# State-space copies through device memory in 512-byte pieces, and the place of one input product in the first tile

### Which function is being tuned?

```python
y_a = gmlp_mixer(u_a, v_a, ...)        # gelu(u) * (W_s layer_norm(gelu(v)) + b) in blocks of 128 rows
y_b = s5_mixer(x_b, ...)               # complex diagonal state space: 32 groups of 16 channels, 64 states
                                       # y = gelu(y); y * sigmoid(y @ w_glu + b_glu)
merged = sigmoid(g_a) * (y_a @ w_branch_a) + sigmoid(g_b) * (y_b @ w_branch_b)
x = x + merged @ w_out
h2 = rms_norm(x)
x = x + (silu(h2 @ w_ffn_gate) * (h2 @ w_ffn_up)) @ w_ffn_down
return rms_norm(x)
```

### What does the change do?

The two transfers with short pieces get 512-byte pieces: in the tile `XT` that ScalarE fills, and in the tile `yT` that it reads, the order of the 512 columns on a partition becomes step, column block, chunk instead of column block, step, chunk. The write to `xt_d` and the read from `y_d` then move, for each partition and step, four blocks of 64 bfloat16 that lie side by side on both sides, where before each block of 64 was a piece of its own. The bytes are the same, and ScalarE's instructions are the same in number and size with other strides. The read from `xt_d` and the write to `y_d` stay.

In tile 0 alone the product `xB` of tile 1 moves from ahead of the output projection to behind its last part; its weights are loaded behind both halves of `w_out`, and ScalarE copies its result out behind the second transposes instead of ahead of the second norm.

```diff
@@ -36,6 +36,8 @@
 Y_AFTER = (9, 13, 17, 21)
 
 
+OUT_FIRST = (("wo", 0), ("wo", 1), ("wo", 2), ("n", 0), ("wo", 3), ("n", 1), ("xB", 0), ("n", 2), ("v", 0), ("n", 3),
+             ("v", 1), ("v", 2), ("v", 3))
 OUT_ORDER = (("xB", 0), ("wo", 0), ("wo", 1), ("wo", 2), ("n", 0), ("wo", 3), ("n", 1), ("v", 0), ("n", 2), ("v", 1),
              ("n", 3), ("v", 2), ("v", 3))
 
@@ -437,15 +439,15 @@
         for m in range(8):
             count_bank(("mA", tt, m), V_mA, 8 * tt + m + 1)
             count_bank(("mB", tt, m), V_mB, 8 * tt + m + 1)
+        if 0 < tt < LAST:
+            count_load(("wB", tt + 1), E_x, 4 * (NTILES + tt + 1) + 4)
+        for h in range(2):
+            count_load(("wo", tt, h), E_wo, 8 * tt + 6 + h + 1)
         if tt == 0:
-            count_load(("wo", tt, 0), E_wo, 8 * tt + 7)
-        if tt < LAST:
             count_load(("wB", tt + 1), E_x, 4 * (NTILES + tt + 1) + 4)
-        for h in range(0 if tt else 1, 2):
-            count_load(("wo", tt, h), E_wo, 8 * tt + 6 + h + 1)
         if tt < LAST:
             count_v_loads(tt + 1)
-        for what, b in OUT_ORDER:
+        for what, b in (OUT_ORDER if tt else OUT_FIRST):
             if what == "wo":
                 for h in range(2):
                     count_bank(("wo", tt, b, h), V_x1, 8 * tt + 2 * b + h + 1)
@@ -520,6 +522,11 @@
 
     lo, hi = slice(0, 64), slice(64, 128)
 
+    def by_step(t):
+
+
+        return t.rearrange("p j f -> p (j f)").rearrange("p (s j c) -> p s j c", s=8, j=4)
+
 
     def sp_program(sync):
         sync.dma_start(out=lam.rearrange("p a g -> p (a g)"), in_=k_lam[:, :]).then_inc(L_lam, 16)
@@ -564,8 +571,8 @@
             sync.wait_ge(A_xt, 4 * i + 4)
             if i >= 2:
                 sync.wait_ge(L_u, 16 * (i - 1))
-            sync.dma_start(out=xt_d[i % 2].rearrange("s p j c -> p j s c"),
-                           in_=XT.rearrange("p j (s c) -> p j s c", c=64)).then_inc(S_xt, 16)
+            sync.dma_start(out=xt_d[i % 2].rearrange("s p j c -> p s (j c)"),
+                           in_=by_step(XT).rearrange("p s j c -> p s (j c)")).then_inc(S_xt, 16)
 
         def chunks_in(i, U):
 
@@ -582,8 +589,8 @@
                 sync.wait_ge(L_yt, 16 * (tt - 1))
             sync.dma_start(out=y_d[tt % 2], in_=Ye(tt)).then_inc(S_ye, 16)
             sync.wait_ge(S_ye, 16 * (tt + 1))
-            sync.dma_start(out=yT(tt).rearrange("p j (s c) -> p j s c", c=64),
-                           in_=y_d[tt % 2].rearrange("(s h) (q j) c -> (h q) j s c", h=16, j=4)).then_inc(L_yt, 16)
+            sync.dma_start(out=by_step(yT(tt)).rearrange("p s j c -> p s (j c)"),
+                           in_=y_d[tt % 2].rearrange("(s h) (q j) c -> (h q) s (j c)", h=16, j=4)).then_inc(L_yt, 16)
 
         for i in range(NTILES + 1):
             if i + 2 < NTILES:
@@ -1121,7 +1128,7 @@
         def xB_out(i, j, XT):
 
             a.wait_ge(E_x, 4 * i + j + 1)
-            a.activation(out=XT[:, j, :].rearrange("p (s n c) -> p n s c", n=4, c=16),
+            a.activation(out=by_step(XT)[:, :, j, :].rearrange("p s (n c) -> p n s c", c=16),
                          in_=bank(("x", i, j)).rearrange("p (n s c) -> p n s c", s=8, c=16), func=AF.Copy).then_inc(A_xt, 1)
 
         def own_xB_out(tt):
@@ -1141,7 +1148,7 @@
             a.wait_ge(L_yt, 16 * (tt + 1))
             for j in range(4):
                 a.activation(out=XT_own(tt)[:, j, :].rearrange("p (n s c) -> p n s c", s=8, c=16),
-                             in_=yT(tt)[:, j, :].rearrange("p (s n c) -> p n s c", n=4, c=16),
+                             in_=by_step(yT(tt))[:, :, j, :].rearrange("p s (n c) -> p n s c", c=16),
                              func=AF.Gelu_apprx_tanh).then_inc(A_yg, 1)
             for j in range(4):
                 a.wait_ge(E_gl, 4 * tt + j + 1)
@@ -1279,6 +1286,8 @@
                 norm_out(n_norm2(tt, 0), hTb, V_s, s_start(8))
             norm2_square(tt, 3)
             norm_out(n_norm2(tt, 1), hTb)
+            if tt == 0:
+                own_xB_out(tt + 1)
             norm_out(n_norm2(tt, 2), hTb)
             if tt < LAST:
                 v_gelu(tt + 1, 0)
```

### What did one profiled run look like?

The page is one execution under the profiler, slowest core; times in us unless marked ns, Lnnn a source line. Parts: engine busy times, 40 slices in busy tenths (PEclk is TensorE's granted clock), DMA queues, the critical chain, the costliest instruction groups (busy, mean ns, idle before and its releaser), DMA issues.

```text
span 2156.9 us, 33428 instructions; the slowest of 8 cores (2131.1 to 2156.9 us)
## 1 busy us (share of the span) xinstructions
PE 1938.6 (90%) x10756; PEld 924.9 (43%) x10756; DVE 1133.6 (53%) x2083; ACT 646.9 (30%) x1103; POOL 249.0 (12%) x389
## 2 busy tenths in 40 slices
PE   2557565687999999999999999999999999999897
PEld 1334322233444444444444444444444444444443
DVE  7837766435446544655365627471738164825412
ACT  5653222141133323241324132412341134213210
POOL 5752010110001000100000000100110011000000
PEclk9777788798999999999999999999999999999999
DMA  7995796969866456554665457446653665364432
GB/s 194 201 192 135 117 241 141 237 128 218 260 225 174 156 168 214 177 176 146 200 221 165 149 176 237 154 135 197 226 182 109 206 225 167 137 186 165 151 131 100
DMA packets 196951, 383.89 MB, mean 178 GB/s; under 512 B 140976, under 2 KB 141360, under 8 KB 165424
## 3 DMA queue, kind: packets, MB, share of 16 engines
q1 hardware_dynamic: 191744, 348.19, 51.2%
q0 software_dynamic: 5040, 33.56, 9.9%
HBM read 351.57 MB, written 62.13 MB: 192 GB/s over the span
## 4 chain that ended last, share of the span: by engine, by line
PE 78%; DMA 7%; DVE 5%; issue 4%; ACT 3%; SPq 2%; POOL 1%; DVEq 0%; ACTq 0%; POOLq 0%
PE ps L910 14%; PE ps L1069 14%; PE ps L1052 13%; PE ps L1045 12%; PE ps L1026 5%; PE ps L847 5%; PE ps L1006 4%; PE ps L838 3%; PE ps L1013 2%; DMA arena<-w_f 2%; DMA arena<-x_prev 2%; PE ps L900 1%; ACT arena L1089 1%; DMA xt_d<-arena 1%; SPq L660 1%
## 5 line engine op out<-in xcount | busy, mean ns | idle before, releaser
L910 PE MATMUL ps<-arena 128*128 128x512 bf16 x1536 | 344.4, 383 | 16.7 <-ACT arena L1167 8.9
L1052 PE MATMUL ps<-arena 128*128 128x512 bf16 x1408 | 337.0, 383 | 14.2 <-DMA arena<-w_f 14.1
L1045 PE MATMUL ps<-arena 128*128 128x512 bf16 x1408 | 337.1, 383 | 8.1 <-DMA arena<-w_f 6.6
L1069 PE MATMUL ps<-arena 128*128 128x512 bf16 x1408 | 305.2, 379 | 0.0
L718 POOL TENSOR_TENSOR arena<-arena 128x1 f32<-128x1 f32 x160 | 51.2, 320 | 1630.5 <-ACT arena L1089 1471.0
L910 PEld LDWEIGHTS ps<-arena 128*128 128x128 bf16 x1536 | 149.2, 99 | 195.6 <-issue 27.1
L1298 ACT ACTIVATE arena<-ps 128x512 f32<-128x512 f32 x176 | 104.5, 598 | 420.1 <-PE ps L1045 388.4
L1089 ACT ACTIVATE arena<-arena 128x1024 bf16<-128x1024 f32 x160 | 169.2, 1057 | 169.4 <-DVE arena L1684 102.7
L1052 PEld LDWEIGHTS ps<-arena 128*128 128x128 bf16 x1408 | 138.4, 99 | 184.8 <-issue 22.1
L1764 DVE TENSOR_TENSOR arena<-arena,ps 128x512 bf16<-128x512 f32 x176 | 119.6, 686 | 178.6 <-PE ps L1052 176.8
L1069 PEld LDWEIGHTS ps<-arena 128*128 128x128 bf16 x1408 | 137.3, 98 | 164.5
(11 more groups left out here) (149 smaller groups left out, 2022.9 us busy)
## 6 DMA issues: line engine op xcount, KB each, us to landing
arena<-w_d SPq DMA_DIRECT2D x193, 1024.0 KB, 6.4
arena<-w_f POOLq DMA_DIRECT2D x24, 1024.0 KB, 16.7
w_d<-arena SPq DMA_DIRECT2D x23, 1024.0 KB, 15.6
arena<-w_d SPq DMA_DIRECT2D x35, 512.0 KB, 5.5
arena<-x_prev SPq DMA_DIRECT2D x32, 512.0 KB, 9.7
arena<-x_own SPq DMA_DIRECT2D x32, 512.0 KB, 6.4
out<-arena SPq DMA_DIRECT2D x32, 512.0 KB, 3.0
arena<-w_d SPq DMA_DIRECT2D x16, 768.0 KB, 7.0
```

Source lines behind the costliest of these rows:

```text
L910: t = pe.matmul(bank(key), w[:, k, i * 128:(i + 1) * 128], hTa[:, k, :], start=(k == 0), stop=(k == 7))
L1045: t = pe.matmul(bank(key), w[:, k, ff * 128:(ff + 1) * 128], hTb[:, k, :], start=(k == 0), stop=(k == 7))
L1052: t = pe.matmul(bank(key), w[:, k, ff * 128:(ff + 1) * 128], hTb[:, k, :], start=(k == 0), stop=(k == 7))
L1069: t = pe.matmul(bank(("d", tt, h, b)), act[:, f, b * 128:(b + 1) * 128], w[:, fi, :], start=(f == 0), stop=(f == NF - 1))
```

### What were the times without the change?

| | before |
|---|---|
| time, median of 3 runs | 2158.04 us (2156.89 to 2233.14) |
| profiled execution | 2158.9 us; span of its slowest core (core 1) 2156.9 us |
| spans of the cores | 2131.1 to 2156.9 us |
| TensorE busy | 1938.6 us (90%) |
| VectorE, ScalarE, GpSimd busy | 53%, 30%, 12% |
| DMA packets | 196951, of which 140976 under 512 B |
| copies through `xt_d` and `y_d` | 16 writes and 16 reads, 8 writes and 8 reads of 512 KB |

### What was expected?

TensorE bounds the kernel from 567 us on, so gains lie in the first quarter: 2158 - 11 (order) - 8 (copies) = 2139 us, 2118 to 2155 eight times in ten; within 2% 0.89.

### Did it help?

Run time went down by 0.79%.

| | before | after |
|---|---|---|
| time, median of five runs each | 2161.23 us | 2145.46 us |
| ratio after to before, 95% interval | | 0.9921 (0.9895 to 0.9946) |
| span of the slowest core (core 1 in both) | 2156.9 us | 2137.5 us |
| spans of the cores | 2131.1 to 2156.9 us | 2122.1 to 2137.5 us |
| DMA packets, of which under 512 B | 196951, 140976 | 123223, 42672 |

The account below looks back on a forecast made before the run.

Parts of the forecast that it names:

- Only the first quarter can move: From 567 us on TensorE is busy 1569.6 of 1590 us, so shorter transfers give at most a few microseconds there.
- The order fills a stand of TensorE: Tile 0: output projection parts (10.4 us) run while TensorE waited 13.4 us for the input product's weights; gain 11 us.
- The strongest way to the other side: Tile 0: product's weights land late, holding TensorE some 15 us; gate and up casts pile up, another 10; about 2170 us.
- The casts of gate and up keep the gain: Behind tile 0's product, these casts start earlier by the 11 us and keep it, though DMA may take some back.
- The copies give 8 us: Copies on the chain, pieces a quarter in number: savings of 4, 4 and 2.5 us, together 10, partly hidden, say 8.
- up to the issue of the last write of the first stretch: First of three copies on the chain, which took 15.1 us: estimated saving 4 us.
- that write, issue to the issue of its read: Second of three copies on the chain, which took 8.6 us: estimated saving 4 us.
- the read back of the output: Third of three copies on the chain, the read from `y_d`, which took 6.05 us: estimated saving 2.5 us.
- The rival that the copies clear the way for the order: Copies-alone forecast: shorter SyncE queue cuts the input product's weight wait to about 5 us; 2144 us, ratio 0.9935; no chance given.

### Why was the prediction right?

The forecast was 2139 us for 2158, the sum of 11 us from the order in tile 0 and 8 us from the copies; measured was a ratio of 0.9921, which is 17 us of 2158 with 12 to 23 in its interval, or 2141 us. Direction, size and place held, and both causes are shown each by itself: with the order alone 9.7 us, because a wait of TensorE for weights goes, and with the copies alone 11.6 us, because TensorE gets to the first merge product of tile 0 earlier (376.0 us for 385.2 on the late cores). How the 8 us of the copies were made up did not hold in every item. Below, the late cores are those four of eight, one of each pair (0 and 1, 2 and 3, ...), that are behind their partner through the first stretch and end last. Spans are those of the later core of each pair, averaged over runs, with a 95% interval.

**Only the first quarter can move.** Held. From the first down product of tile 0 to the end, every core of every profile, before, after and in the four experiments, takes 1587.8 to 1589.9 us. On core 1 TensorE is busy for nearly 99% of the time from 567 us on (1569.6 of 1590 us before), so transfers that land sooner there are waited for by nothing that counts, though 14 of the 24 shortened transfers lie behind 400 us.

**The order fills a stand of TensorE.** Held, and this is one of the two causes. Before, TensorE stood 13.4 us on the slowest core in front of tile 1's input product, because its weights were still loading, while the weights of the output projection were already there. With the product behind the projection that wait is gone on all cores. With the order alone, copies untouched, the ratio is 0.9955 (0.9925 to 0.9986): 9.7 us; the spans of the later core of each pair give 9.9. The forecast took 11 from the row of the slowest core, which had the longest of these waits: the other three late cores waited 9.4, 5.6 and 9.5 us. A wait on one core of eight is not the wait of the core that is last, once the one is gone. The strongest way to the other side, that the load would now land late and hold TensorE up in the middle of the projection, did not come: after the change no core waits for that load. A weak relative did: TensorE waited for the projection's own weights, 1.2 and 1.6 us on two cores after the change, and 4.4 and 6.4 us on two cores with the order alone.

**The casts of gate and up keep the gain.** Held. From the end of `v` to the first down product core 1 took 107.2 us before and 107.8 after, with the start 19 us earlier. DMA is busy for 93 to 94% of this stretch in both kernels, and TensorE waits for casts in it for 20.7 us before and 21.2 after. That the casts begin sooner because ring buffers come free sooner fits this, but was not tested by itself.

**The copies give 8 us.** Right in kind, and this is the other cause. With the copies alone, order untouched, the ratio is 0.9946 (0.9918 to 0.9974): 11.6 us, with 5.6 to 17.7 in its interval. The span of the later core of each pair fell by 8.7 us (±1.3), so 8 fits. The forecast made it of 4, 4 and 2.5 us (10.5, put down as 10 and cut to 8). These items did not all hold:

| step | forecast | late cores, average before and with the copies alone |
|---|---|---|
| up to the issue of the last write of the first stretch | 4 us, at one write | 256.3 to 251.8 us, -4.5 |
| that write, issue to the issue of its read | 4 us | 7.1 to 3.9 us, -3.2 |
| the read back of the output | 2.5 us | with the write alone changed the first merge product began at 376.9, with both at 376.0, -0.9 |
| first merge product begins | 8 us | 385.2 to 376.0 us, -9.2 |

The first merge product scatters: with the order alone, where nothing ahead of it is changed, the later core of each pair came to it at 382.3 us and issued that last write at 255.3, so up to 3 us of the -9.2 and 1 us of the -4.5 may be chance. The read back shows no gain in its own row on core 1, where it took 6.27 us on the chain after the change and 6.05 before. Yet the spans put it at 2.9 us (±1.1): 2147.6 us with the write alone, 2144.7 with both. So its 2.5 us came out, but not through the row that they were read from. The 4 us of the first item were taken from one long row of 15.1 us, and that they came out is luck: the row stood on the chain, but the next in line, a load of rows, took 18.8 us in the same place after the change, and VectorE's sums behind it moved up by only 2.3 us (163.0 to 160.7). How the rest is spread over the eight writes was not taken apart. So a row on the chain does not say what a faster transfer will give.

That the length of the pieces counts shows in the times from issue to landing (core 1, count, KB each, median us). Before:

```profile
xt_d<-arena SPq DMA_DIRECT2D x16, 512.0 KB, 9.6
arena<-xt_d SPq DMA_DIRECT2D x16, 512.0 KB, 5.2
y_d<-arena SPq DMA_DIRECT2D x8, 512.0 KB, 7.4
arena<-y_d SPq DMA_DIRECT2D x8, 512.0 KB, 7.1
```

and after:

```profile
xt_d<-arena SPq DMA_DIRECT2D x16, 512.0 KB, 7.4
arena<-xt_d SPq DMA_DIRECT2D x16, 512.0 KB, 5.0
y_d<-arena SPq DMA_DIRECT2D x8, 512.0 KB, 7.9
arena<-y_d SPq DMA_DIRECT2D x8, 512.0 KB, 4.9
```

All four move 512 KB. The first and the last had 128-byte pieces and have 512-byte ones; the second and third have 4 KB on a partition in both kernels. On core 1, at 512 bytes the write takes what the write of 4 KB pieces takes (7.4 and 7.9 us), the read what the read of 4 KB pieces takes (4.9 and 5.0 us); at 128 bytes both took 2.2 us more. Core 1 shows the difference large: on average over the eight cores the write's median fell from 8.9 to 7.7 us and the read's from 6.0 to 4.6, and with 4 KB pieces they are 7.6 and 5.1 us after the change. The Trainium skill, "DMA: Bandwidth & Descriptors", section Specifications, puts the smallest transfer for line rate at 512 B and says that below it the engine reads, modifies and writes. By that rule the pieces now stand just at the edge, and this trace agrees: between 512 bytes and 4 KB no difference is left that shows (7.7 and 7.6 us for the writes, 4.6 and 5.1 for the reads). What happens inside the engine below 512 bytes no run here shows.

**Do the two add up?** The ratios multiply to 0.9901 (0.9946 x 0.9955), 21 us; 0.9921 was measured with both. Within the intervals that is the same. By the spans of the later core of each pair the parts are 8.7 and 9.9 us and both together 15.1, some 3.5 us less than the sum; but the runs with both were not taken beside the others, so a small overlap is neither shown nor excluded. The rival that the copies clear the way for the order, by a shorter queue ahead of the weight load, falls: with the copies alone the late cores still waited for that load, 8.9 us on average for 9.5 before.

**What stays open.** Through which wait of the first 380 us the copies' gain reaches the first merge product, and through which wait the 2.9 us of the read back count. The chain before ran from the last write through a store of weights to a cast in GpSimd's queue. With that store put ahead of the copy, the cast came 14.5 us earlier on the late cores and the first merge product at 379.8 us, between the 376.0 of the longer pieces and the 382.3 and 385.2 of two kernels that are alike up to there; the spans fell by 2.6 us for 8.7. So it is not that cast alone. Whether it is VectorE, the read of the state-space input or the general load on the DMA engines was not taken apart.

### What carries over to other kernels?

When a transfer has a layout with pieces of 128 bytes, look whether both sides have neighbours that can be made to lie together; here four to a piece made a 512 KB transfer 1.2 to 1.4 us shorter on average, and that counted only in the quarter of the kernel in which TensorE was not the limit. A wait for a load is worth filling with work whose operands are there already: moving one product behind another took 9.7 us off the time, with no transfer made faster. And when all cores count, size such a term by the wait on every late core, since the row of the slowest one is picked for being long: its wait of 13.4 us was 9.5 on average, and its 23.0 us of transposes were 10.0 to 13.3 on the other three late cores.

### What did the runs show of the hardware that was not expected?

The cores of a pair do not run alike. In the kernel before, the four late cores reached tile 0's first merge product at 385.2 us on average and their partners at 372.0, with the same program and the same amount of data. With the copies alone the late cores came to 376.0 and the partners to 369.5: 9.2 us earlier on the cores that set the time and 2.5 on the others at this point. Which core of a pair is late changes from run to run, so it is not the program that picks it; why one is late was not tested. In the stretch where TensorE is the limit all cores run alike to within about 2 us (1587.8 to 1589.9).

The same load of 1 MB, the weights of tile 1's input product, took from 10.0 to 17.7 us from its issue until its reader began, on the late cores of the kernel before and of the one with the copies alone. In the kernel before, the one that went out last, at 412.4 us, was the quickest (10.0 us), and those that went out at 398 to 403 us on the other three late cores took 14.5 to 17.5 us. So an issue that is 9 to 14 us earlier brought the data only 4 to 7 us earlier.
